# The first attention's relative biases: written 128 times and read the right way round, without the mirror product

## The diff under test

The scratch becomes 24 x 128 x 383: every row is written 128 times, by one transfer whose source repeats. `RelLoad` reads copy p for partition p, with a start that moves backward by one element per partition, which gives the queries in their own order. `RelMirror` and the constant `mirror` go. The rows wait for their write in `rstd`, which the gating overwrites later, instead of in the arena; the write has a semaphore of its own. VectorE, not TensorE, now waits for the bias table, and the track of the attention is laid over 0.05 to 0.97 of the segment.

```diff
-        "mirror": np.eye(P, dtype=np.float32)[::-1],
...
-        scratch_rel = nc.dram_tensor("scratch_rel", (NG * HG, TOEP), F32, kind="Internal").ap()
+        scratch_rel = nc.dram_tensor("scratch_rel", (NG * HG, P, TOEP), F32, kind="Internal").ap()
...
-        rel_rows = at(18432, TOEP)
+        rel_rows = rstd[:, 0:TOEP]
...
                 sp.dma_start(rpb_rows[0:8 * RPB_R, 48:48 + RPB_C], W["rpb"]).then_inc(bias_in, 16)
-                sp.dma_start(scratch_rel, rel_rows[0:NG * HG, :]).then_inc(bias_in, 16)
-                sp.wait_ge(bias_in, 32)
+                again = rel_rows[0:NG * HG, :].rearrange("p (o n) -> p o n", o=1).to_broadcast([NG * HG, P, TOEP])
+                sp.dma_start(scratch_rel, again).then_inc(rel_written, 16)
+                sp.wait_ge(bias_in, 16)
                 sp.dma_start(scratch_rpb, rpb_rows[0:8 * RPB_R, :]).then_inc(bias_in, 16)
...
                 if i == 0:
-                    dve.wait_ge(bias_in, 48)
+                    dve.wait_ge(bias_in, 32)
...
                 if i == SG:
+                    dve.wait_ge(rel_written, 16)
...
                 sp.wait_ge(scan_out, SH // 2)
+                sp.wait_ge(rel_written, 16)
                 for s in range(2):
-                    sp.dma_start(relbias[:, :, s, :], bass.AP(scratch_rel.tensor, P * s,
-                                                              [[1, P], [TOEP, NG * HG], [1, P]])).then_inc(rel_in, 16)
...
-        class RelMirror(Stage):
-            n = 6
...
-                    te.matmul(psum[:, SIDE + b % 4, :], C("mirror"), self.flat(b), start=True, stop=True
-                              ).then_inc(rel_turned, 1)
...
-                    ve.tensor_copy(self.flat(b), psum[:, SIDE + b % 4, :]).then_inc(rel_ready, 1)
+                    sp.dma_start(relbias[:, :, s, :], bass.AP(scratch_rel.tensor, P * s + P - 1,
+                                                              [[TOEP - 1, P], [P * TOEP, NG * HG], [1, P]])
+                                 ).then_inc(rel_in, 16)
...
                 if u == 0:
-                    pe.wait_ge(rel_ready, 12)
+                    pe.wait_ge(gate_ms, 2)
...
                     dve.wait_ge(a1_scores, i + 1)
+                    if i == 0:
+                        dve.wait_ge(rel_in, 64)
...
-            ([RelMirror(), Attention1(), TurnAttention1()], 0, 1),
+            ([Attention1(), TurnAttention1()], 0.05, 0.97),
```

More of the change, by code:

```diff
@@ L258, in build @@
         te, ve, se, ge = nc.tensor, nc.vector, nc.scalar, nc.gpsimd
-        counts = {"bias": 48, "normed": 0, "sums": 0, "norm_sum": 0,
+        counts = {"bias": 32, "normed": 0, "sums": 0, "norm_sum": 0,
                   "norm_av": 0, "norm_vv": 0, "hidden": 0, "heads": 0, "turns": 0, "turned_hi": 0, "pairs": 0, "joint": 0,
@@ L863, in vector @@
                         ve.tensor_scalar(a, a, 0.5, None, ALU.mult)
-        rel_mm = sem("rel_rows_ready")
+        rel_mm, rel_written = sem("rel_rows_ready"), sem("rel_rows_written")
         class RelRows(Stage):
@@ L1221, in sync @@
                 sp.wait_ge(scan_out, SH // 2)
+                sp.wait_ge(rel_written, 16)
                 for s in range(2):
-                    sp.dma_start(relbias[:, :, s, :], bass.AP(scratch_rel.tensor, P * s,
-                                                              [[1, P], [TOEP, NG * HG], [1, P]])).then_inc(rel_in, 16)
-        rel_turned, rel_ready = sem("rel_bias_mirrored"), sem("rel_bias_ready")
-        class RelMirror(Stage):
-            n = 6
[L1231 to L1240, removed]
-                    te.matmul(psum[:, SIDE + b % 4, :], C("mirror"), self.flat(b), start=True, stop=True
-                              ).then_inc(rel_turned, 1)
-            def vector(self, dve, step, i):
-                for b in (2 * i, 2 * i + 1):
-                    dve.wait_ge(rel_turned, b + 1)
-                    ve.tensor_copy(self.flat(b), psum[:, SIDE + b % 4, :]).then_inc(rel_ready, 1)
+                    sp.dma_start(relbias[:, :, s, :], bass.AP(scratch_rel.tensor, P * s + P - 1,
+                                                              [[TOEP - 1, P], [P * TOEP, NG * HG], [1, P]])
+                                 ).then_inc(rel_in, 16)
         a1_scores, a1_max, a1_exp, a1_turned, a1_copied, a1_pv, a1_out, a1_rows, a1_hi, a1_ready = (
@@ L1621, in __init__ @@
                 self.stat = small[:, 128:128 + 16].rearrange("p (b n) -> p b n", b=4)
-                self.joint0 = take("joint", 0)
                 joint, single = take("joint", 0), take("single", 0)
```

## The computation

```python
def rel_bias_block(rel_bias_g, dilation, n_steps):
    qi = jnp.arange(ATTN_BLOCK)[:, None]
    kj = jnp.arange(2 * ATTN_BLOCK)[None, :]
    steps = jnp.clip(qi + ATTN_BLOCK - kj, 0, n_steps)
    bucket = t5_causal_bucket(steps * dilation)
    return jnp.transpose(rel_bias_g[bucket], (2, 0, 1)).astype(jnp.float32)
...
logits = jnp.einsum('znqhd,znkhd->znhqk', qb, kw) * (HEAD_DIM ** -0.5) + bias
logits = jnp.where(valid[None, :, None], logits, -jnp.inf)
m = jnp.max(logits, axis=-1, keepdims=True)
p = jnp.exp(logits - m)
```

## Where the time went without the edit

| what | value |
|---|---|
| median of 3 runs | 2590.28 us (2585.96 to 2595.58) |
| the profiled execution: time / span | 2593.13 us / 2591.3 us |
| busy: TensorE products, weight loads, VectorE, ScalarE | 96%, 83%, 52%, 40% |
| granted TensorE clock, mean | 0.985 |
| mean traffic | 144 GB/s, 372.28 MB |
| the product of `RelRows` starts | 112.12 us |
| twelve chunk loads of `w_z` issued from 103.4 to 145.2 us | one every 3.8 us |
| chunks of `w_z`, 512 KB: issue to landing, median | 5.4 us |

### Its profile

How to read it: one execution, slowest core, us unless ns; L and a number is a source line. 1 busy time by engine, 2 the same in 40 slices (tenths; PEclk the granted TensorE clock), 3 DMA queues, 4 the chain that set the end, 5 groups by cost and what they waited for, 6 DMA issues and landing times. The chain is left out here.

```text
span 2591.3 us, 37219 instructions
## 1 busy us (share of the span) xinstructions
PE 2494.1 (96%) x15710; PEld 2161.8 (83%) x15710; DVE 1335.6 (52%) x2198; ACT 1035.0 (40%) x1660; POOL 0.2 (0%) x4
## 2 busy tenths in 40 slices
PE   7999999989999999999888999999999998988999
PEld 6998789978998888888567888888888887878999
DVE  6657454655554333456886433335333337846553
ACT  5534444444433223146562322213222226744443
POOL 0000000000000000000000000000000000000000
PEclk9999999999999999999998999999999999999999
DMA  8986733488862333335102333333333336502564
GB/s 307 306 266 215 244 122 99 139 311 303 313 227 87 94 96 97 98 114 187 58 1 66 90 98 98 98 98 90 98 98 97 95 93 171 186 18 66 175 183 147
DMA packets 146727, 372.28 MB, mean 144 GB/s; under 512 B 20330, under 2 KB 67074, under 8 KB 146562
## 3 DMA queue, kind: packets, MB, share of 16 engines
q1 hardware_dynamic: 146274, 369.59, 44.4%
q10 hardware_dynamic: 288, 0.31, 0.1%
HBM read 368.71 MB, written 1.15 MB: 143 GB/s over the span
## 5 line engine op out<-in xcount | busy, mean ns | idle before, releaser
L298 DVE TENSOR_TENSOR weights_lo<-weights_raw,weights_hi 128x1024 fp32r<-128x1024 f32 (+2 forms) x547 | 657.4, 1212 | 485.0 <-ACT weights_hi L292 482.9
L350 PE MATMUL psum<-normed_hi,weights_hi 128*128 128x256 f32 (+2 forms) x2664 | 884.1, 332 | 22.6 <-DVE normed_lo L629 6.5
L350 PE MATMUL psum<-normed_lo,weights_hi 128*128 128x256 f32 (+2 forms) x2664 | 869.9, 327 | 0.0
L350 PE MATMUL psum<-normed_hi,weights_lo 128*128 128x256 f32 (+2 forms) x2664 | 869.3, 326 | 0.0
L292 ACT CAST weights_hi<-weights_raw 128x1024 fp32r<-128x1024 f32 (+2 forms) x547 | 562.7, 1035 | 374.1 <-DMA weights_raw<-in_w_down 254.3
L350 PEld LDWEIGHTS psum<-normed_hi,weights_hi 128*128 128x128 f32 (+1 forms) x2664 | 512.0, 192 | 86.0 <-issue 35.1
L350 PEld LDWEIGHTS psum<-normed_lo,weights_hi 128*128 128x128 f32 (+1 forms) x2664 | 513.2, 193 | 41.5 <-issue 1.2
L350 PEld LDWEIGHTS psum<-normed_hi,weights_lo 128*128 128x128 f32 (+1 forms) x2664 | 512.9, 193 | 40.7
L350 PE MATMUL psum<-hidden_hi,weights_hi 128*128 128x512 f32 (+1 forms) x594 | 217.6, 366 | 0.0
L350 PE MATMUL psum<-hidden_hi,weights_lo 128*128 128x512 f32 (+1 forms) x594 | 217.1, 365 | 0.0
L350 PE MATMUL psum<-hidden_lo,weights_hi 128*128 128x512 f32 (+1 forms) x594 | 217.0, 365 | 0.0
(11 more groups left out here) (264 smaller groups left out, 2724.1 us busy)
## 6 DMA issues: line engine op xcount, KB each, us to landing
weights_raw<-in_w_gu SPq DMA_DIRECT2D x220, 512.0 KB, 3.6
weights_raw<-in_w_down SPq DMA_DIRECT2D x110, 512.0 KB, 3.6
arena<-in_w_mod SPq DMA_DIRECT2D x72, 512.0 KB, 7.1
weights_raw<-in_w_x SPq DMA_DIRECT2D x24, 512.0 KB, 7.4
resid<-in_w_mod SPq DMA_DIRECT2D x24, 512.0 KB, 7.6
normed_raw<-in_w_mod SPq DMA_DIRECT2D x24, 512.0 KB, 6.9
under_normed_hi<-in_w_mod SPq DMA_DIRECT2D x24, 512.0 KB, 7.2
weights_raw<-in_w_qk SPq DMA_DIRECT2D x24, 512.0 KB, 3.7
```

The lines of the kernel that those rows point to most:

```text
L298: ve.tensor_tensor(w_lo[:, c % RING, a], w_raw[:, c % RING, a], w_hi[:, c % RING, a].bitcast(F32), ALU.subtract).then_inc(lo_ready, 1)
L350: last = te.matmul(out, a, b, start=start and n == 0, stop=stop and n == 2)
```

## Forecast, written ahead of the run

The prediction took TensorE to bound the kernel where the change acts, and summed 2590.3 - 11.3 (mirror products removed) + 2 (stall from the write) = 2581 us, 8 times in 10 between 2573 and 2594.

## Measured

The kernel now needs 0.63% more time.

The changed kernel takes 2606.32 us (median of 6 runs, 2603.98 to 2609.61), the kernel before 2588.45 us (2584.45 to 2595.58, 6 runs, same chip). The ratio is 1.0063, 95% interval 1.0048 to 1.0079: the change makes the kernel 17.9 us slower by the medians. The ratio is not the quotient of the two medians, which is 1.0069; both lie in the interval. The profiled execution has a span of 2604.1 us and a granted clock of 0.982.

A forecast was written before the change was run, and what follows sets the result against it.

The forecast's parts named there:

- What leaves TensorE there leaves the path: Around the first attention and bias-row write, TensorE is always busy; removing twelve f32 products was to save 11.3 us.
- Some 15 us of full transfer: The 4.7 MB write of the bias rows, estimated at 15 us at the queues' earlier 319 GB/s.
- The ring leaves about 17 us: Six weight chunks, one used every 3.8 us, hold some 23 us; minus a 5.4 us landing, about 17 us.
- I expect the ring to hide most of it: The ring of weight chunks was to cover most of the bias rows' write, leaving 2 us of stall.
- The reads of the biases cost no more: The two bias reads keep size and row count and are issued 50 us ahead of use; no change counted.
- The strongest way to the other side: Write from 24 partitions spreads unevenly over 16 engines, starves TensorE some 25 us, 2604 us; slower by over 0.5%: 0.14.

## Looking back

### Why the prediction was wrong

The prediction was 2581 us, made of 11.3 us won on TensorE and 2 us lost to the new write. The kernel took 2606.32 us, 17.9 us more than before. The main cause is the one transfer that writes 4.7 MB: with that write alone, and the mirror product kept, the kernel took 2615.68 us against 2590.36, which is 25.3 us more; with the same 4.7 MB cut into 16 transfers between the weight loads, and no mirror, it took 2584.22 us, 6.1 us less than before.

- **"What leaves TensorE there leaves the path": right.** With the mirror gone and the rows written once (which leaves the queries in the opposite order) the kernel took 2581.33 us against 2590.36, 9.0 us less where 11.3 us had been counted. By the runs' 95% interval the gain lies between 5.4 and 12.2 us, which holds the 11.3, so a smaller size isn't shown.
- **"Some 15 us of full transfer": the first failed step.** The 15 us came from 319 GB/s, a rate that loads of 128 partitions had reached. The write from 24 partitions ran at 146 GB/s with a DMA share of 0.71, and its row-sized packets (1532 bytes) ran over 33.0 us in the trace. With the rows on 96 partitions the same bytes started at 279 GB/s and took 21.2 us, TensorE waited 9.6 instead of 23.2 us, and the kernel took 2595.60 us.
- **"The ring leaves about 17 us": near in size, but set against too short a write.** TensorE worked on from the issue at 116.0 us to 131.5 us, 15.5 us. Then it stood still for 23.2 us, until a modulation chunk that had been issued behind the write came in. It was the modulation's ring, not that of the weights, that TensorE met first; ScalarE waited for a weight chunk just as long, 25.7 us.
- **"I expect the ring to hide most of it", 2 us of stall: the second failed step.** TensorE waited 23.2 us. The step counted the write as bytes that share the queues. But the loads behind it weren't even issued: the next small transfer held SyncE for 20.5 us instead of 0.3, the next weight chunk left at 138.9 instead of 116.6 us, and it took 14.2 us to land instead of some 5. How much of the wait is SyncE's hold and how much the write ahead in the queues was not separated; where the write's landing was recorded, TensorE went on 3.1 and 3.6 us after it (with the rows on 96 and on 48 partitions). Cut into 16 pieces, the same bytes raised the DMA share to 0.93 from 168 to 200 us, where it is 0.80 without them, and TensorE had no wait at all from 90 to 260 us.
- **The clock was not in the sum.** TensorE had been idle since 131.5 us when its granted clock fell to 0.50, the 1.2 GHz level, at about 137 us, and it stayed there until about 160.6 us. TensorE had work again from 154.7 us, so some 6 us of work ran at half speed, an estimated 3 us. With the write alone TensorE waited 22.7 us; 22.7 and 3 make 26 us, near the 25.3 us that this kernel lost. The Trainium skill, "TensorE: Matmul & The Clock Gate", section "Part 1: The HAM clock gate", states that the throttled clock is the default and that activity releases it. This trace agrees, with 0.50 in and just behind the gap and 1.00 ahead of it.
- **"The reads of the biases cost no more": right.** They landed in 10.5 and 15.2 us, against 10.6 and 15.3 before, only 27.5 us later.
- **The strongest way to the other side, "an uneven write starves TensorE for some 25 us, which gives 2604 us", is what happened in the main.** The write took 2.2 times 15 us and the starving 23.2 us. That its time was 2 us off is in part luck: it left out the clock, it counted 11.3 us won where 9.0 was measured, and started from 2590.3 us where six runs gave 2588.45, so it forecast 13.7 us of loss against 17.9 measured. Whether the write was uneven over the engines was not measured. It had been given too small a chance, for the sum took a rate measured on 128 partitions for a write that leaves from 24.

### What to carry to other kernels

A transfer beside a busy stream is priced by how long it occupies the queue and its issuer, not by its bytes at the stream's rate. Take the rate from a transfer of the same shape, and count narrow sources as slow until a trace says otherwise; the early rate is not enough, for a write that began at 186 GB/s took as long as one at 146 (33.1 and 33.0 us). If that time is longer than the rings behind it hold (15.5 us here), cut the transfer into pieces and spread them between the loads: the write cost 25.3 us as one transfer and about 3 us in 16 (2584.22 against 2581.33 us with each row written once). A product that leaves a full TensorE is worth about its busy time (9.0 us measured, with a 95% interval of 5.4 to 12.2, for 11.3 us of products).

### What the runs showed of the hardware

- A transfer that repeats 24 rows 128 times moved 146 GB/s from 24 neighbouring partitions, 191 GB/s at first from every fourth of 96, 186 GB/s at first from 48 neighbours and 279 GB/s at first from 96, with DMA shares of 0.71, 0.75, 0.96 and 1.02. Its packets ran over 33.0, 32.0, 33.1 and 21.2 us. The Trainium skill, "SBUF — State Buffer", section "Door 1: The DMA port swizzle", states that the rate depends on how many of 16 ports the partitions reach, and by its table these four reach 6, 16, 8 and 16. The trace agrees in part: the lowest early rate belongs to 6 ports and the highest to 16, but the other layout with 16 ports began at only 191 GB/s, with a share of 0.75, and the waits of TensorE (23.2, 22.3, 22.8 and 9.6 us) don't follow from the ports alone.
- Issuing isn't free when a long transfer is ahead: SyncE needed 0.9 us for the 4.7 MB transfer itself and 20.5 us for the 59.5 KB behind it, 11.2 us when the long one ran from 96 partitions, and 0.3 us without it.
- TensorE's granted clock fell from 1.00 to 0.50 in a gap of 23.2 us and was still 0.50 for the first 6 us of work behind it.
